# A hybrid decoder step: the first sequence's key pages two pairs to a slot, queries spread by DMA, decode softplus on ScalarE

## The chip, the cores and the metric

The kernel runs on one NeuronCore of one Trainium2 chip. The metric is the device time of one execution in microseconds (us), lower is better. A run of this kernel can be told from no change at about 1%.

## What is computed

One inference step of one layer. A prompt of 1024 tokens and a decode batch of 8 sequences with one new token each go through the same weights: adaLN-modulated RMSNorm, one input projection into eight parts, a gated short convolution beside stick-breaking attention, an output projection, a norm and the residual. All arithmetic that matters here is float32.

```python
z = q.k / 8 + b_h                            # both for the prompt (causal) and for decode
log_keep = log_sigmoid(-z)                   # = -softplus(z)
after = reverse_cumsum(log_keep) - log_keep  # sum over the later keys
a = exp(log_sigmoid(z) + after)              # the weight of a key
o = a @ v
```

For decode, each sequence's 4096 past keys and values lie in 32 pages of 128 rows by 512 floats (256 KB) in a paged pool. Page numbers come from a table, so each page is loaded by its own DMA whose address is read from the table at run time. Keys and values of 8 sequences are 512 pages, 128 MB; everything else is small beside them.

## The kernel before, in words

The prompt's projections and attention are done in four **groups** of two heads (128 channels). Group g also carries the decode work of sequences 2g and 2g+1: the scores of both against all their key pages, and the value sums of sequence 2g-1 (left from the group before) and of sequence 2g. The values of sequence 7 are left to the output stage behind the last group. Group 0 is written out, the others are passes of a loop on each engine. Every engine walks the same hand-written list of 32 **slots** per group (`SLOTS`; t in the code); semaphores tie them together, and each engine does its list strictly in order.

- **TensorE (PE).** Slots 0 to 5 project Q and K, slots 6 and 7 and a short piece behind them the prompt's values. From slot 8 on slot t handles attention unit u = t-8 (24 units of up to four 128x128 blocks): `scores(u)`, `outputs(u-4)`, a part of the remaining projections, and `turn(u-1)` (L1257), the transposes of the log weights that VectorE has finished. Decode work is put between: `spread_q` (L1216), `key_rows` (L1285), `cumulate` (L1221), `own_heads_T` (L1234), and in the slots that `quad_of` (L91) names, `page_values` (L1228): the product of four value pages with their weights, called a **quad** here. A sequence has eight quads, Q0 to Q7. Those of sequence 2g-1 stand in slots 1, 3, 5, 7, 8, 10, 12 and 14, those of sequence 2g in slots 22 to 33.
- **SyncE (SP)** issues nearly all DMAs, in order. In slot t it reads two page numbers (L342), waits until the product four pairs earlier is done, and issues the two DMAs (L350) of key **pair** t (pairs 0 to 15 belong to sequence 2g, 16 to 31 to sequence 2g+1) into a ring of four pairs; then, in a quad's slot, two value pairs into another ring of four. The slots 12 and 13 also write the prompt's values and keys out (L386, L390).
- **GpSimd (POOL)** multiplies key pair t by the query, which lies in `qb` on all 128 partitions (L513), into one of two buffers `prod`. It also does `decode_scores` (L479), `decode_softplus` (L487) and parts of the SiLU.
- **VectorE (DVE)** sums each product over the head's channels one slot later (`reduce_pair`, L956), and does `clamp` (L964), `log_weights` (L973) for the prompt's units, in each slot the log weights first, then clamps, then the reduction. It makes the query: `seq_q` (L835) picks the sequence's row, PE spreads it over the partitions with a matrix of ones (`spread_q`), and `seq_q_copy` (L842) copies it to `qb`. It also copies keys and outputs out of PSUM, clamps the decode scores (`decode_clamp`, L853), and in group 0 does `gates` (L816), whose first operation the second matmul of `gate_sums` (L1172) waits for. At a group's end it does the convolution, the norm's sums and the outputs.
- **ScalarE (ACT)** evacuates projections, computes Relu, Exp and Ln of the units and the attention weights, the SiLU steps and the decode Exp and Ln (`decode_ln`, L643), and issues the weight slices' DMAs.

The decode scores of a sequence, once all 16 pairs are in, go through `decode_scores`, a clamp at 40, Exp, Ln, `decode_softplus`, `cumulate` and `decode_log_weights` (L859) to `decode_a` (L649), which gives the weights for the quads.

## Time and profile before

| what | value |
|---|---|
| median of 3 runs | 928.55 us (921.08 to 929.78) |
| the profiled execution: its time | 918.09 us |
| its span, from first to last instruction | 916.3 us |
| PE busy | 841.5 us (92%) |
| DVE busy | 522.6 us (57%) |
| POOL busy | 366.2 us (40%) |
| ACT busy | 337.1 us (37%) |
| key and value page DMAs | 512 of 256 KB |
| first matmul of groups 1, 2, 3 | near 234, 416 and 597 us |
| output stage | from 775 us |

The shares are averages over the whole span; what limits a stretch is read from the waits in it. In rows of the trace, the number in square brackets is the time in which the engine sat idle before the piece, with the engine and tile that ended the wait. A TensorE clock of 1.00 is 2.4 GHz.

### The profile page before, as it was taken

Reading aid. Unit: us, or ns where it says so; the run is one execution under the profiler, and the core shown is the slowest. Engines: PE = TensorE matmul, PEld = TensorE weight load, DVE = VectorE, ACT = ScalarE, POOL = GpSimd, SP = SyncE. Lnnn points to the kernel's source line nnn. Section 1 sums busy time; section 2 is a strip of 40 time slices with the busy share of each in tenths; the row PEclk is TensorE's granted clock in tenths of the full one; section 3 lists DMA queues with packets and bytes.
Section 4 is the critical chain, followed back from the end, with each engine's and each line's share of the span. In section 5 each row is a group of like instructions: output and inputs, shape, how many; then the busy total and the mean of one; then the engine's idle time right before and its main releaser. Section 6 shows DMA issues by size and latency. Waiting matters only on the chain.

```text
span 916.3 us, 15549 instructions
## 1 busy us (share of the span) xinstructions
PE 841.5 (92%) x4281; PEld 491.0 (54%) x4281; DVE 522.6 (57%) x739; ACT 337.1 (37%) x649; POOL 366.2 (40%) x186
## 2 busy tenths in 40 slices
PE   0899988999999789998998899999997999899996
PEld 0456744555676355555764555657655556434442
DVE  2543498785434578854346888443578884232435
ACT  6311146653202467522025576120265641121112
POOL 0006446661084557610845776017547840100000
PEclk9989999999999899999999999999999999999999
DMA  9986744777278847764778577637786777473201
GB/s 326 330 268 207 221 146 145 230 248 238 90 231 251 271 142 235 247 197 129 233 241 277 183 233 241 203 119 240 256 263 207 241 228 250 179 237 132 72 23 48
DMA packets 128052, 189.14 MB, mean 206 GB/s; under 512 B 9680, under 2 KB 50685, under 8 KB 127952
## 3 DMA queue, kind: packets, MB, share of 16 engines
q1 hardware_dynamic: 96752, 172.27, 56.9%
q10 hardware_dynamic: 31200, 15.73, 6.1%
q8 instruction: 39, 0.64, 0.3%
q14 instruction: 61, 0.50, 0.2%
HBM read 179.49 MB, written 8.49 MB: 205 GB/s over the span
## 4 chain that ended last, share of the span: by engine, by line
PE 63%; SPq 11%; issue 9%; DVE 7%; DMA 4%; POOL 3%; ACT 2%; DVEq 0%; POOLq 0%; ACTq 0%
PE ps L1104 58%; SPq L350 5%; SPq L342 5%; PE ps L1262 3%; POOL prod L513 3%; DVE ps L984 2%; DMA ring<-in_cache_v_dram 2%; PE ps L1145 1%; DMA pages<-in_page_table_dram 1%; DVE zc L990 1%; DVE zd L960 1%; SPq L310 1%; DMA hT<-in_w_out_dram 1%; DVE xy L788 1%; DVE zc L970 1%
## 5 line engine op out<-in xcount | busy, mean ns | idle before, releaser
L513 POOL TENSOR_TENSOR prod<-ring,qb 128x1024 f32<-128x1024 f32 x128 | 306.6, 2405 | 332.7 <-DVE zd L960 146.9
L1104 PE MATMUL ps<-hT,wsl 128*128 128x344 f32 x1344 | 431.0, 462 | 4.5 <-issue 4.5
L1104 PEld LDWEIGHTS ps<-hT,wsl 128*128 128x128 f32 x1344 | 243.3, 192 | 160.1 <-issue 50.1
L960 DVE TENSOR_REDUCE zd<-prod 128x16 f32<-128x1024 f32 x128 | 155.2, 1213 | 41.1 <-POOL prod L513 41.1
L970 DVE TENSOR_SCALAR zc<-ps,bsb 128x512 f32<-128x512 f32 (+3 forms) x96 | 55.0, 613 | 90.7 <-PE ps L1104 90.2
L547 ACT ACTIVATE rise<-ps,bsh 128x512 f32<-128x512 f32 (+3 forms) x96 | 55.5, 578 | 66.9 <-DVE zc L970 66.5
L1104 PE MATMUL ps<-ring,apad 128*8 128x512 f32 x512 | 68.8, 610 | 11.6 <-DMA ring<-in_cache_v_dram 11.6
L547 ACT ACTIVATE av<-ps 128x512 f32<-128x512 f32 (+3 forms) x96 | 46.6, 486 | 86.4 <-PE ps L1262 86.0
L984 DVE TENSOR_TENSOR_SCAN ps<-rise,ps 128x512 f32<-128x512 f32 (+3 forms) x64 | 65.5, 1023 | 13.7 <-ACT ps L547 12.9
L1104 PE MATMUL ps<-hT,xy 128*128 128x512 f32 x160 | 72.1, 594 | 1.1 <-DMA hT<-in_w_out_dram 1.1
L1262 PE MATMUL ps<-ident,zc 128*128 128x128 f32 x288 | 48.5, 278 | 20.5 <-DVE zc L990 20.5
L1104 PEld LDWEIGHTS ps<-wsl,hT 128*128 128x128 f32 (+1 forms) x576 | 63.4, 181 | 6.4 <-issue 5.0
L1104 PE MATMUL ps<-wsl,hT 128*128 128x128 f32 (+1 forms) x576 | 65.9, 275 | 0.0
L1262 PEld LDWEIGHTS ps<-ident,zc 128*128 128x128 f32 x288 | 36.4, 142 | 46.7 <-DVE zc L990 28.4
L990 DVE TENSOR_TENSOR zc<-zc,ps 128x512 f32<-128x512 f32 (+3 forms) x96 | 52.9, 551 | 2.2
L1104 PEld LDWEIGHTS ps<-hT,xy 128*128 128x128 f32 x160 | 30.1, 190 | 40.4 <-issue 38.1
L547 ACT ACTIVATE sp<-zc 128x512 f32<-128x512 f32 (+3 forms) x96 | 49.6, 517 | 0.0
L547 ACT ACTIVATE ps<-sp 128x512 f32<-128x512 f32 (+3 forms) x96 | 47.5, 495 | 3.0
L1104 PE MATMUL ps<-kT,qT 64*128 64x512 f32 (+3 forms) x192 | 44.0, 535 | 1.4 <-ACT av L547 1.4
L1104 PE MATMUL ps<-av,vN 128*64 128x128 f32 x576 | 42.0, 281 | 0.0
L540 POOL TENSOR_TENSOR rs<-ss,half 128x1 f32<-128x1 f32 x8 | 4.3, 542 | 90.9 <-DVE ss L1088 90.9
L1104 PEld LDWEIGHTS ps<-av,vN 128*64 128x64 f32 x576 | 30.5, 136 | 13.3 <-issue 8.4
(215 smaller groups left out, 668.4 us busy)
## 6 DMA issues: line engine op xcount, KB each, us to landing
ring<-in_cache_k_dram SPq DMA_DIRECT2D x256, 256.0 KB, 3.0
ring<-in_cache_v_dram SPq DMA_DIRECT2D x256, 256.0 KB, 3.0
wsl<-in_w_in_dram ACTq DMA_DIRECT2D x30, 512.0 KB, 5.3
ring<-in_w_ada_dram SPq DMA_DIRECT2D x6, 2048.0 KB, 11.1
xy<-in_x_prompt_dram SPq DMA_DIRECT2D x2, 2048.0 KB, 10.1
out_dram<-oT SPq DMA_DIRECT2D x8, 512.0 KB, 3.9
ring<-in_x_prompt_dram SPq DMA_DIRECT2D x8, 512.0 KB, 6.8
hT<-in_w_out_dram SPq DMA_DIRECT2D x5, 512.0 KB, 6.2
```

What stands on the lines that cost most here:

```text
L310: sp_e.dma_start(xs, x_sample.rearrange("b l d -> (b l) d")).then_inc(small_in, 16)
L342: _, numbers = nc.values_load_multi_w_load_instructions(pages[0:1, bass.ds(seq * PAGES + (PAGES - 2 - r), 2)], engines=[mybir.EngineType.S ...
L350: sp_e.dma_start(dst[:, j, :], src).then_inc(full, 16)
L513: pool.tensor_tensor(prod[:, t % 2].rearrange("p (j c) -> p j c", j=2), kring[:, t % 4], qb[:, t // 16].unsqueeze(1).to_broadcast([P, 2, H ...
L547: nc.scalar.activation(out, in_, func, **kw).then_inc(done, 1)
L788: v.tensor_scalar(xy[:, t, :], xy[:, t, :], rs[:, t:t + 1], None, ALU.mult).then_inc(x_scaled, 1)
L960: v.tensor_reduce(zd[:, t // 16, :, r:r + 2], prod[:, t % 2].rearrange("p (j h d) -> p h j d", j=2, h=NH), AX_X, ALU.add)\
L970: v.tensor_scalar(zc[:, u % 3, lo:QC], ps[:, Z + u % 3, 0:QC - lo], bsb[:, bass.ds(2 * g + h, 1)], CLAMP, ALU.add, ALU.min).then_inc(zc_re ...
L984: v.tensor_tensor_scan(back(sums), back(rise[:, par_, lo + 1:QC + 1]), back(sums), start, ALU.add, ALU.add).then_inc(scan_done, 1)
L990: v.tensor_tensor(zc[:, u % 3, lo:QC], zc[:, u % 3, lo:QC], sums, ALU.subtract)\
L1104: return nc.tensor.matmul(out, l, r, start=start, stop=stop, skip_group_check=True)
L1262: last = nc.tensor.transpose(ps[:, Z + u % 3, P * j:P * (j + 1)], zc[:, u % 3, lo + P * j:lo + P * (j + 1)], ident[:, :])
```

## The change

- **Keys.** The first sequence's 16 pairs of a group are loaded and multiplied two to a slot in slots 0 to 7, the second's 16 pairs two in three slots from slot 8 (`pairs_at`).
- **Queries.** In group 0 one matmul sums the four partial rows of the decode queries (`query_rows`), ScalarE copies them, SyncE writes them to DRAM and waits; from there each sequence's query is loaded onto all partitions by one DMA (`load_q`). `seq_q`, `spread_q` and `seq_q_copy` go.
- **Decode softplus.** Instead of VectorE's two clamps, ScalarE takes Abs, Relu, Exp and Ln (`decode_logs`), for the first sequence of a group in slot 10.
- **Copies.** The key rows and the first half of the outputs are copied by ScalarE (`key_rows_copy`, `out_copy`). `key_rows(0)` and `key_rows(1)` move to slots 6 and 7.
- **Values.** The quads of sequence 2g-1 move to slots 1, 2, 4, 6, 7, 8, 10 and 12, those of sequence 2g to slots 18, 20, ... 32.
- **The rest** of the decode chain moves earlier and the SiLU later by some slots.

```diff
+def pairs_at(slot):
+
+    if slot < 8:
+        return (2 * slot, 2 * slot + 1)
+    i = slot - 8
+    return () if i % 3 == 2 else (16 + i - i // 3,)
+
 def quad_of(slot):
-    for parity, slots in ((1, (1, 3, 5, 7, 8, 10, 12, 14)), (0, (22, 24, 26, 28, 30, 31, 32, 33))):
+    for parity, slots in ((1, (1, 2, 4, 6, 7, 8, 10, 12)), (0, (18, 20, 22, 24, 26, 28, 30, 32))):
...
@@ sync
+            def load_q(g, k):
+                sp_e.dma_start(qb[:, k, :], q_rows[bass.ds(2 * g + k, 1), :].to_broadcast([P, HALF])).then_inc(q_full[k], 16)
...
             def body(g, first, last):
+                if not first:
+                    sp_e.wait_ge(prod_ready, 32 * g - 16)
+                    load_q(g, 0)
                 for t in range(SLOTS):
-                    numbers = pair_numbers(2 * g + t // 16, 2 * (t % 16))
-                    if not (first and t < 4):
-                        sp_e.wait_ge(prod_ready, 32 * g + t - 3)
-                    load_pair(kring[:, t % 4], cache_k, numbers, k_full[t % 4])
+                    for p in pairs_at(t):
+                        numbers = pair_numbers(2 * g + p // 16, 2 * (p % 16))
+                        if not (first and p < 4):
+                            sp_e.wait_ge(prod_ready, 32 * g + p - 3)
+                        load_pair(kring[:, p % 4], cache_k, numbers, k_full[p % 4])
+                    if first and t == 1:
+                        sp_e.wait_ge(qs_copied, 2)
+                        sp_e.dma_start(q_rows, qsP[0:NB, :]).then_inc(q_out, 16)
+                        sp_e.wait_ge(q_out, 16)
+                        load_q(g, 0)
+                        load_q(g, 1)
+                    if not first and t == 3:
+                        sp_e.wait_ge(prod_ready, 32 * g)
+                        load_q(g, 1)
...
-                    if t == 12:
+                    if t == 10:
                         sp_e.wait_ge(pj_free, PJ * g + 8)
...
-                    if t == 13:
+                    if t == 12:
                         sp_e.wait_ge(ms_free, MS * g + M_KN1 + 1)
...
@@ gpsimd
+                    for p in pairs_at(t):
+                        if p % 16 == 0:
+                            pool.wait_ge(q_full[p // 16], 16 * g + 16)
+                        pool.wait_ge(k_full[p % 4], 32 * (8 * g + p // 4 + 1))
+                        if not (first and p < 2):
+                            pool.wait_ge(red_done, 32 * g + p - 1)
...
-                    if t == 17:
+                    if t == 9:
                         decode_scores(g, 0, first)
-                        silu_min(g, 0)
-                    if t == 18:
+                    if t == 10:
                         decode_softplus(g, 0)
-                    if t in (19, 25):
-                        silu_mul(g, t // 25)
-                    if t == 23:
-                        silu_min(g, 1)
+                    if t in (19, 28):
+                        silu_min(g, t // 28)
+                    if t in (22, 31):
+                        silu_mul(g, t // 31)
@@ scalar
+            act.wait_ge(qs_ps, 2)
+            run(qsP[0:NB, :], ps[0:NB, DB, :], ACT.Copy, qs_copied)
...
-            def decode_ln(g, k):
-                act.wait_ge(d_zx, 2 * g + k + 1)
-                run(zx[:, :], zx[:, :], ACT.Exp, d_exp)
+            def decode_logs(g, k):
+                act.wait_ge(d_zb, 2 * g + k + 1)
+                run(zx[:, :], zb[:, :], ACT.Abs, d_abs)
+                run(spd[:, :], zb[:, :], ACT.Relu, d_rise)
+                act.wait_ge(d_abs, 2 * g + k + 1)
+                run(zx[:, :], zx[:, :], ACT.Exp, d_exp, scale=-1.0)
                 act.wait_ge(d_exp, 2 * g + k + 1)
                 run(zx[:, :], zx[:, :], ACT.Ln, d_ln, bias=1.0)
+
+            def key_rows_copy(g, n, first):
+                act.wait_ge(ms_full, MS * g + M_KN0 + n + 1)
+                if n == 0 and not first:
+                    act.wait_ge(group_done, g)
+                if n < 2:
+                    run(kN[:, 4 * n:4 * (n + 1), :], ps[:, MB, :].rearrange("p (t c) -> p t c", t=4), ACT.Copy, ms_free)
...
+            def out_copy(g):
+                act.wait_ge(pv_done, NU * g + 8)
+                act.wait_ge(kout, 16 * (g + 1))
+                run(oT[:, 0:QC], ps[:, OB, :], ACT.Copy, o_free)
...
                         if t == 7:
+                            key_rows_copy(g, 0, first)
                             evac(g, first, last, 8)
+                            key_rows_copy(g, 1, first)
...
+                    if t == 9:
+                        key_rows_copy(g, 2, first)
+                    if t == 19:
+                        out_copy(g)
-                    if t in (14, 15, 16):
+                    if t in (16, 17, 18):
...
-                    if t in (20, 21, 22):
+                    if t in (23, 24, 25):
...
-                    if t == 17:
-                        decode_ln(g, 0)
-                    if t == 20:
+                    if t == 10:
+                        decode_logs(g, 0)
+                    if t == 16:
                         decode_a(g, 0, first)
@@ vector
-                seq_q(g, 0)
-                seq_q_copy(g, 0)
...
                     if t > 0:
-                        reduce_pair(g, t - 1)
-                    if t == 18:
-                        out_copy(g, 0)
+                        for p in pairs_at(t - 1):
+                            reduce_pair(g, p)
                     if first and t in (6, 12):
                         gates(t // 12)
...
+                    if t == 14:
+                        decode_log_weights(0)
+                        if not first:
+                            own_heads(1)
                     if t == 16 and not first:
-                        own_heads(1)
-                    if t == 17:
-                        if not first:
-                            own_heads_copy(1)
-                        decode_clamp(0)
-                    if t == 20:
-                        decode_log_weights(0)
+                        own_heads_copy(1)
@@ tensor
+                def query_rows():
+                    pe.wait_ge(qs_copied, 1)
+                    mm(ps[0:NB, DB, :], e32[:, 0:NB], qsP[:, :], True, True).then_inc(qs_ps, 1)
...
-                    if t == 2:
-                        spread_q(0)
+                    if first and t == 0:
+                        query_rows()
+                    if t in (6, 7):
+                        key_rows(t - 6)
...
-                    if t == 19:
+                    if t == 12:
                         cumulate(0)
-                    if t in (8, 9, 10):
-                        key_rows(t - 8)
+                    if t == 8:
+                        key_rows(2)
...
-                    if t == 12:
-                        spread_q(1)
-                    if t == 17 and not first:
+                    if t == 15 and not first:
                         own_heads_T(1)
```

## Rows read from the trace of the kernel before

**Rows 1.** Waits of PE over the span: total us, times, longest us.
```profile
PE ps L1262 <- DVE zc L990: 20.5, 13, 3.7
PE ps L1104 <- DMA ring<-in_cache_v_dram: 11.6, 7, 3.7
```

**Rows 2.** The same for the output stage alone, 770 to 916 us.
```profile
PE ps L1104 <- DMA ring<-in_cache_v_dram: 2.8, 2, 1.5
```

**Rows 3.** Chain that ended last, group 2, slots 11 and 12: start, us, what.
```profile
479.65 0.47 SPq L342
...
480.90 0.33 SPq L350
481.41 4.39 DMA ring<-in_cache_v_dram
485.85 3.06 PE ps L1104 x10
```

**Rows 4.** SP's timeline in group 3: start us, us, DMA issues merged.
```profile
597.62 4.05 SPq L350 DMA_DIRECT2D ring<-in_cache_v_dram  x4
618.60 3.22 SPq L350 DMA_DIRECT2D ring<-in_cache_k_dram  x4
...
658.11 3.11 SPq L350 DMA_DIRECT2D ring<-in_cache_v_dram  x4
...
669.04 3.15 SPq L350 DMA_DIRECT2D ring<-in_cache_v_dram  x4
```

**Rows 5.** PE's timeline in group 3: quads (ring,apad) and one `key_rows`.
```profile
608.29 1.05 PE L1104 MATMUL ps<-ring,apad 128*8 128x512 f32 x8
...
648.85 1.06 PE L1104 MATMUL ps<-ring,apad 128*8 128x512 f32 x8
...
651.10 0.60 PE L1289 MATMUL ps<-ident,kT 128*128 128x128 f32 x4
...
665.29 1.06 PE L1104 MATMUL ps<-ring,apad 128*8 128x512 f32 x8 [1.02 <-DMA ring<-in_cache_v_dram]
...
675.08 1.06 PE L1104 MATMUL ps<-ring,apad 128*8 128x512 f32 x8 [0.63 <-DMA ring<-in_cache_v_dram]
```

**Rows 6.** DVE's timeline across the start of group 3.
```profile
604.13 1.22 DVE L952 TENSOR_TENSOR ssa<-ssa,gab 128x1024 f32<-128x1024 f32 x1
608.57 0.49 DVE L839 TENSOR_SCALAR om<-qsP,e 128x512 f32<-128x512 f32 x1 [3.22 <-issue]
...
618.46 1.22 DVE L960 TENSOR_REDUCE zd<-prod 128x16 f32<-128x1024 f32 x1 [2.71 <-POOL prod L513]
```

**Rows 7.** PE's groups by shape: the spreading matmuls, busy us, mean ns, idle.
```profile
L1104 PE MATMUL ps<-om,ones 128*128 128x512 f32 x16 | 8.2, 592 | 0.0
```

**Rows 8.** DVE's timeline in slot 17 of group 2.
```profile
513.29 2.33 DVE L856 TENSOR_SCALAR spd<-zb 128x256 f32<-128x256 f32 x1
```

**Rows 9.** PE's timeline at the same place.
```profile
517.86 0.66 PE L1262 MATMUL ps<-ident,zc 128*128 128x128 f32 x4 [2.64 <-DVE zc L990]
```

**Rows 10.** Costliest groups of the page: products and reductions, mean ns.
```profile
L513 POOL TENSOR_TENSOR prod<-ring,qb 128x1024 f32<-128x1024 f32 x128 | 306.6, 2405 | 332.7 <-DVE zd L960 146.9
...
L960 DVE TENSOR_REDUCE zd<-prod 128x16 f32<-128x1024 f32 x128 | 155.2, 1213 | 41.1 <-POOL prod L513 41.1
```

**Rows 11.** The page's DMA issues: KB each, median us to landing.
```profile
ring<-in_cache_v_dram SPq DMA_DIRECT2D x256, 256.0 KB, 3.0
```

**Rows 12.** POOL's timeline in group 0: its first six products.
```profile
71.25 14.19 POOL L513 TENSOR_TENSOR prod<-ring,qb 128x1024 f32<-128x1024 f32 x6 [45.36 <-DVE qb L844]
```

**Rows 13.** PE's timeline in group 0, slot 6: the second `gate_sums` matmul.
```profile
95.32 1.12 PE L1104 MATMUL ps<-ssa,e 128*128 128x512 f32 x2 [0.84 <-DVE rows L823]
```

**Rows 14.** DVE's timeline there: the first operation of `gates`.
```profile
94.58 0.68 DVE L823 TENSOR_TENSOR rows<-ps,ub 8x512 f32<-8x512 f32 x1 [7.89 <-PE ps L1104]
```

**Rows 15.** ACT's timeline in group 3: copy of the second value block.
```profile
645.61 0.60 ACT L547 ACTIVATE vN<-ps 128x512 f32<-128x512 f32 x1 [6.55 <-PE ps L1104]
```

**Rows 16.** A window behind a 3.7 us wait; the column behind POOL is the clock.
```profile
314.00:322.00 8.00, 8.00 (x29) 4.31 (x30) 1.78 (x2) 3.88 (x6) 4.73 (x2) 0.69 0.77 239
```

More of the change, by code:

```diff
@@ L65 @@
 PJ = 24
-MS = 7
-M_QB0, M_KN0, M_KN1, M_KNS, M_QB1, M_CUM0, M_CUM1 = range(MS)
+MS = 5
+M_KN0, M_KN1, M_KNS, M_CUM0, M_CUM1 = range(MS)
 PARTS = [(t, 0, t + 1) for t in range(4)]
@@ L203, in stick_breaking_mixer @@
         ms_full = sem("ms_full"); ms_free = sem("ms_free")
-        qsel_ready = sem("qsel_ready")
+        q_out = sem("q_out"); q_full = [sem(f"q_full{k}") for k in range(2)]
         z_full = sem("z_full"); zc_ready = sem("zc_ready"); exp_done = sem("exp_done")
@@ L236, in stick_breaking_mixer @@
         stN = qb[0:2 * NB, 1, :].rearrange("p (r c) -> p r c", c=P)
-        cT = zb[:, :].rearrange("p (k c) -> p k c", k=KT)
+        cT = apad[:, :, :]
         bb = ub[:, 2:2 + D]
@@ L392, in body @@
                 load_quad(g, first, SLOTS)
-                load_quad(g, first, SLOTS + 1)
             run_groups(sp_e, body)
@@ L702, in body @@
                 decode_a(g, 1, first)
+                act.wait_ge(o_free, g + 1)
                 act.wait_ge(ob_ready, g + 1)
@@ L833, in gates @@
                     v.wait_ge(ssa_zero, 1)
-            def seq_q(g, k):
-                if k == 0 and isinstance(g, int):
-                    v.wait_ge(qs_copied, 1)
-                v.tensor_scalar(qsel[:, :], qsP[:, :], e32[:, bass.ds(2 * g + k, 1)], None, ALU.mult)\
-                    .then_inc(qsel_ready, 1)
-            def seq_q_copy(g, k):
-                v.wait_ge(ms_full, MS * g + (M_QB1 if k else M_QB0) + 1)
-                v.tensor_copy(qb[:, k, :], ps[:, MB, :]).then_inc(ms_free, 1)
             def body(g, first, last):
@@ L926, in body @@
                 lk(v.scalar_tensor_tensor(hcb[:, 0:SEQ], ub[:, 0:SEQ], tap(0), hcb[:, 0:SEQ], ALU.mult, ALU.add))
-                out_copy(g, 1)
+                out_copy(g)
                 own_heads(0)
@@ L991, in log_weights, with out_copy @@
                     .then_inc(lw_ready, 1)
-            def out_copy(g, c):
-                v.wait_ge(pv_done, NU * g + (8 if c == 0 else NU))
-                if c == 0:
-                    v.wait_ge(kout, 16 * (g + 1))
-                v.tensor_copy(oT[:, QC * c:QC * (c + 1)], ps[:, OB, :]).then_inc(o_free if c == 0 else ob_ready, 1)
-                if c == 1:
-                    v.wait_ge(ob_ready, g + 1)
+            def out_copy(g):
+                v.wait_ge(pv_done, NU * (g + 1))
+                v.wait_ge(o_free, g + 1)
+                v.tensor_copy(oT[:, QC:2 * QC], ps[:, OB, :]).then_inc(ob_ready, 1)
+                v.wait_ge(ob_ready, g + 1)
             run_groups(v, body)
@@ L1214, in misc_ready @@
                         pe.wait_ge(ms_free, MS * g + n)
-                def spread_q(k):
-                    misc_ready(M_QB1 if k else M_QB0)
-                    pe.wait_ge(qsel_ready, 2 * g + k + 1)
-                    mm(ps[:, MB, :], ones[:, :], qsel[:, :], True, True).then_inc(ms_full, 1)
+                def query_rows():
+                    pe.wait_ge(qs_copied, 1)
+                    mm(ps[0:NB, DB, :], e32[:, 0:NB], qsP[:, :], True, True).then_inc(qs_ps, 1)
                 def cumulate(k):
```

48 lines of the change are left out of this document (14 added, 34 removed).

## The prediction

> **What bounds the kernel now.** I began with PE's waits, since PE is busy 841.5 of the span's 916.3 us: only what PE computes, or waits for, moves the end. Of its idle time 20.5 us are waits for VectorE's log weights and 11.6 us waits for value pages [rows 1], of which 2.8 us lie in the output stage [rows 2]; so 8.8 us in the groups. The chain says what the value pages wait for: not for memory but for SP. Link follows link of reading two page numbers and issuing [rows 3] until one landing, 4.4 us, ends PE's wait. SP's timeline prices it: between the first key DMA at 618.60 and the first DMA of Q6 at 658.11 lie 17 pairs (K4 to K12 and Q2 to Q5) [rows 4], **2.32 us a pair**, with no pause beyond the reading of numbers. So in slots 4 to 14 SP is full, and PE touches its limit twice, at Q6 by 1.02 and at Q7 by 0.63 us [rows 5]. The last DMA of Q6 is issued near 660.9 and of Q7 near 671.9 (a run's start plus its length less one issue of 0.33); they reach PE 4.4 and 3.2 us later [rows 4, 5].
>
> SP stands idle from 601.7 to 618.6 [rows 4], because key pair 4 waits for product 0, which waits for the query: VectorE begins the group at 608.57, yet the first reduction comes at 618.46 [rows 6].
>
> **Removed.** (1) The spreading matmuls: sixteen instructions, 8.2 us [rows 7], all in PE's order. `query_rows` adds one such matmul, 1.0. Net **-7.2**. (2) VectorE's waits: the longest of each group sits where the first clamp of decode takes 2.33 us [rows 8] and PE idles 2.64 behind it [rows 9]. The clamps, the copies of keys and of half the outputs, and the query work leave VectorE, and of 24 reductions in slots 8 to 31 at 1.2 us [rows 10] eight move to slots where it has nothing else. I keep 4.0 of the 20.5 (1.5 behind `gates` in group 0, the rest where ScalarE's SiLU moves to): **-16.5**; bounds -8 and -20.5. (3) The old waits for value pages, **-8.8**, replaced below. (4) Slow clock behind such waits: after the 3.7 us wait the granted clock was 0.69 over 8 us [rows 16], so 8 x 0.31 = 2.5 us lost; with two shorter ones I take **-5** (bounds -2.5 and -7.5).
>
> **Added: the value pages in groups 1 to 3.** I walk group 3 by its own clock.
> - Products 0 and 1 need only pages, query and two free buffers, so they are done before the boundary; SP then has K4, K5, Q0 and Q1 out. Product 2 needs the first reduction, which can start at 608.6 [rows 6]. Reduction 1.2 plus product 2.4 [rows 10] plus handoffs: SP resumes with K6 at **612.4**, 6.2 earlier than now and two pairs ahead.
> - But by Q7 it must now issue K6 to K19 and Q2 to Q7: 14 + 12 = 26 pairs, where before it had K4 to K14 and Q2 to Q7, 23. The last DMA goes out 25 pitches, 0.5 for the pair's second issue, and 0.8 for the values' write and the second query load later: 670.2 at a pitch of 2.26 (the 4.52 us or so that two pairs take at best: a run of 3.11 plus 1.4 for the next numbers), 671.7 at 2.32. With 3.2 to 4.4 for landing it reaches PE between 673.4 and 676.1. That is the moment at which it does now (675.08).
> - PE wants it at slot 12 instead of 14. Without any wait it would be there at 664.3: from Q0 at 608.29 to the quad of slot 8 are 40.6 us [rows 5], less one spreading matmul, plus one more quad (these cancel), plus two `key_rows` of 0.6 moved ahead, 41.8; from there to slot 12's quad 665.29 - 1.02 - 648.85 = 15.4, less those 1.2: 14.2.
> - So PE is 9.1 to 11.8 us late; I take 10.3 in each of three groups: **+31** (bounds 27 and 35). The same recursion puts the waits at Q2 (slot 4), Q5 (slot 8) and Q7, some 4, 2 and 3 us. Group 0 has no such quads.
> The second half of a group is safe: 12 key and 16 value pairs, 65 us of SP's time in over 100.
>
> **Added elsewhere.** (5) Group 0's gates. Its first product stays near 71.3 [rows 12]: the query now goes by ScalarE copy, a write, a wait and a load behind K0 to K3, roughly 64 plus two landings of 3.0 [rows 11] and issues. Before its slot-6 `gates` VectorE now takes reductions 10 and 11 too. Product 11 ends 12 x 2.37 later (14.19 for six), at 99.7; reduction and the gate operation of 0.68 [rows 14] make 101.6. PE would start its second matmul there at 95.3 [rows 13] plus 0.6: **+5.7** (bounds 3 and 8). (6) `key_rows(1)` in slot 7 waits for ScalarE's copies of values and of the first key rows, 0.6 each [rows 15] and handoffs: 1.4 a group, in groups 1 to 3 within the lateness above, so **+1.4** for group 0. (7) `out_copy` on ScalarE follows the projection at slot 19's end, PE has the next scores before it needs it: 0 to 0.6 a group, I take 0.3, **+1.2**. (8) Slow clock behind the new waits, 1.5 in each group: **+6** (bounds 0 and 10).
> Costed at nothing: ScalarE's four decode operations of 256 columns, each under the 0.6 of rows 15, on an engine busy 37% (uncovered, 2 us a sequence); load_q, one issue, in (5) and the walk; the decode chain, `cumulate` in slot 12 coming, by the walk above, some 8 us after its input; products, no longer near PE's path except by `gates`.
>
> The TensorE clock in one place more. The row shows 0.69 of 2.4 GHz, that is part of the window at 1.2, behind a 3.7 us wait for a page [rows 16].
> The Trainium skill ("TensorE: Matmul & The Clock Gate", section "HAM oscillation — how this bites in real kernels") says that PE waiting on a DMA between bursts starts the next burst at the low clock each time; this row agrees. It speaks against the change, which trades short waits for long ones. Without (4) and (8) the sum would be 1 lower.
>
> **Sum.** Removed 7.2 + 16.5 + 8.8 + 5 = 37.5; added 31 + 5.7 + 1.4 + 1.2 + 6 = 45.3. Net **+7.8 us**, 918.1 to 925.9 for the profiled execution. The median shown, 928.55, is 10.5 above that execution; on it the same sum gives **936**.
>
> **Rivals.**
> - A, the forecast: SP's pitch binds in slots 2 to 12. For it: SP is the chain there now [rows 3], and the pitch is one of issuing. Own range 926 to 946.
> - B, faster. The pages come in time: SP gets further ahead than I have it, the point being whether K6 goes out before about 602 instead of 612. Then the 31 and its 4.5 of slow clock fall away, `key_rows` costs 1.4 in four groups (+4.2): 7.8 - 31 - 4.5 + 4.2 = -23.5, 905. Against: two product buffers hold product 2 to the first reduction, and that to VectorE's loop start [rows 6].
> - C, a wash on the faster side: landing times of 3.0 [rows 11], the short pitch and all VectorE waits gone: 27 for 31, 20.5 for 16.5, less slow clock (3): 7.8 - 4 - 4 - 3 = -3, 925.
> - D, ScalarE becomes the late engine around slots 16 to 25, where SiLU, `decode_a` and the output copy meet: two waits of 1.3 a group more, +10: 946. Against: 37% busy, and SiLU had its crowd before.
> - E, the query's way through DRAM is slow: every us behind 71.3 is one more at the gates; 5 us gives 941.
>
> **Chances.** A 0.48, B 0.19, C 0.17, D 0.10, E 0.06. A measurement here tells about 1%, 9.3 us, from no change. A splits in two at 938: 0.26 within, 0.22 slower; C is within but for 0.02; B is faster; D and E are slower but for 0.02. Faster 0.21, same 0.43, slower 0.36. Range: 911 to 946 leaves out most of B (0.13) and the far end of D and A (0.07).
>
> **What will show it.** In the trace after: SP issuing without pause from K6 to Q7 at 2.3 us a pair; K6 some 4 us behind VectorE's first reduction; PE waits for value pages at slots 4, 8 and 12 of groups 1 to 3, 25 us or more in sum instead of 8.8; waits for log weights under 6; one wait of 5 to 6 at the second `gate_sums` matmul of slot 6, near 100 us; no group of spreading matmuls. I am wrong if the pair takes well under 2.26, if SP runs past K6 before VectorE's loop start, or if PE's waits for value pages stay under 15.

## The result, and the profile after

The changed kernel takes **931.05 us** (median of 20 runs, 925.66 to 940.84); the kernel before, run beside it, 924.92 (20 runs, 915.72 to 931.28). The ratio is **1.0081, 95% interval 1.0059 to 1.0102**: about 7.5 us slower (6.1 by the two medians), within the 1% that I called no change. The forecast was +7.8 us. Its absolute figure, 936, was added to a median of three runs, 928.55; the median of twenty is 3.6 lower.

The profiled execution of after has a span of 929.7 us and took 931.5, close to its median. That of before, 918.1, lies 6.8 below the median of its 20 runs, so the difference of the two spans, 13.4 us, is larger than the one that the medians show. Part of that is the clock: the mean granted clock was 0.985 in before's profiled execution and 0.972 in after's, where the median of after's executions is 0.973 and those of the kernel before on three other chips are 0.974 to 0.980. The 13.4 us split into 3.0 us of PE busy time (841.5 to 844.5) and 10.4 us of PE idle time. From the page:

```profile
span 929.7 us, 15511 instructions
PE 844.5 (91%) x4267; PEld 493.1 (53%) x4267; DVE 496.3 (53%) x691; ACT 349.2 (38%) x682; POOL 362.1 (39%) x186
PE 50%; SPq 15%; issue 15%; DMA 7%; POOL 5%; ACT 4%; DVE 3%; ACTq 0%; POOLq 0%; DVEq 0%
```

The last line is the chain that ended last, by engine: SP's queue and "issue" have 30% of it, where they had 20%. VectorE lost 26 us of work and PE's work by count is smaller, and yet the span is longer. PE's waits over the span (total us, times, longest) say what for; they answer to [rows 1]:

```profile
PE ps L1120 <- DMA ring<-in_cache_v_dram: 24.4, 13, 6.1
PE ps L1120 <- DVE rows L876: 6.4, 2, 5.6
PE ps L1278 <- DVE zc L1008: 5.9, 7, 1.9
PE ps L1305 <- ACT oT L572: 4.7, 4, 1.2
PE ps L1120 <- ACT av L572: 4.3, 5, 1.0
PE ps L1120 <- issue: 2.1, 3, 1.1
PE ps L1120 <- DMA ring<-in_w_ada_dram: 1.3, 2, 0.9
PE ps L1120 <- ACT oT L572: 1.1, 4, 0.3
```

Waits for VectorE's log weights fell from 20.5 to 5.9 us, as the change could have it. Waits for value pages rose from 11.6 to 24.4: 23.1 of them in groups 1 to 3 (6.0, 9.8 and 7.3), 1.3 in the output stage. New are the gates (+4.8), `key_rows` behind ScalarE (L1305, +4.7) and prompt weights behind ScalarE (`av`, +2.9).

SP's timeline in group 2 (start us, us, DMA issues merged), from K6 to the last value block, answers to [rows 4]:

```profile
434.34 3.46 SPq L359 DMA_DIRECT2D ring<-in_cache_k_dram  x4
438.09 0.33 SPq L369 DMA_DIRECT2D qb<-q_rows  x1
439.85 3.10 SPq L359 DMA_DIRECT2D ring<-in_cache_k_dram  x4
444.37 3.11 SPq L359 DMA_DIRECT2D ring<-in_cache_v_dram  x4
448.91 7.61 SPq L359 DMA_DIRECT2D ring<-in_cache_k_dram  x8
457.95 4.11 SPq L359 DMA_DIRECT2D ring<-in_cache_v_dram  x4
...
492.18 3.12 SPq L359 DMA_DIRECT2D ring<-in_cache_v_dram  x4
```

From K6's first DMA to Q7's last (492.18 + 3.12 - 0.33 = 494.97) are 60.6 us; less 0.5 and 0.8 as in the forecast, that is 2.37 us for each of 25 pitches. The row of four pairs, 7.61 us, holds no pause (three pitches of 2.26 and 0.84 for the last two issues); the excess over 2.26 comes from pauses such as the 0.35 us in the row of 3.46, and from single issues that took longer, 0.99 us in the row of 4.11. Piece by piece the chain shows what a pair is made of when nothing waits:

```profile
468.99 0.47 SPq L351
469.49 0.15 SPq L351
469.75 0.15 SPq L351
470.24 0.33 SPq L359
470.75 0.33 SPq L359
471.25 0.47 SPq L351
```

One load of two page numbers (0.47), register work on each (0.15), two DMA issues (0.33), small gaps: 471.25 - 468.99 = **2.26 us**, and in this stretch all of it is on the chain. PE's timeline in group 2 shows the other end, and answers to [rows 5]:

```profile
428.67 1.06 PE L1120 MATMUL ps<-ring,apad 128*8 128x512 f32 x8
...
451.06 1.90 PE L1120 MATMUL ps<-ring,apad 128*8 128x512 f32 x8 [6.08 <-DMA ring<-in_cache_v_dram]
...
475.54 0.66 PE L1305 MATMUL ps<-ident,kT 128*128 128x128 f32 x4 [1.18 <-ACT oT L572]
...
481.00 1.05 PE L1120 MATMUL ps<-ring,apad 128*8 128x512 f32 x8 [1.46 <-DMA ring<-in_cache_v_dram]
...
497.82 1.17 PE L1120 MATMUL ps<-ring,apad 128*8 128x512 f32 x8 [1.72 <-DMA ring<-in_cache_v_dram]
```

The first row is Q0, the last Q7, in slot 12. The longest wait is the one at Q2, in slot 4; its eight matmuls then take 1.90 us instead of 1.06. The same happens in group 3, where the longest wait is again at Q2, in a window behind the wait of 4.74 us there (the column behind POOL is the granted clock):

```profile
627.00:635.00 8.00, 3.94 (x14) 2.28 (x12) 4.48 (x4) 0.46 (x1) 8.00 (x4) 1.00 0.75 253
635.00:643.00 8.00, 7.32 (x19) 3.57 (x20) 2.44 (x2) 0.00 (x0) 5.54 (x4) 0.57 0.76 219
```

Mean clock 0.57 of 2.4 GHz over the 8 us behind the wait, so most of them at 1.2 GHz. The Trainium skill ("TensorE: Matmul & The Clock Gate", section "HAM oscillation — how this bites in real kernels") says that a burst behind a DMA wait starts at the low clock; the row agrees. It does not hold for every wait here: behind the 1.46 us at 481.00 the eight matmuls take 1.05 us, as they do without a wait.

### The profile page after: what moved, and what is told of

It reads as the page before. It is cut to its first block, busy times and chain, and to the rows that moved or that the text cites. A ratio compares the mean times of both kernels' runs of the same rounds, so it can differ in the third digit from the quotient of the medians.

```text
span 929.7 us, 15511 instructions
## 1 busy us (share of the span) xinstructions
PE 844.5 (91%) x4267; PEld 493.1 (53%) x4267; DVE 496.3 (53%) x691; ACT 349.2 (38%) x682; POOL 362.1 (39%) x186
## 4 chain that ended last, share of the span: by engine, by line
PE 50%; SPq 15%; issue 15%; DMA 7%; POOL 5%; ACT 4%; DVE 3%; ACTq 0%; POOLq 0%; DVEq 0%
PE ps L1120 47%; SPq L351 7%; SPq L359 7%; POOL prod L539 5%; PE ps L1278 3%; DMA ring<-in_w_ada_dram 3%; DMA ring<-in_cache_k_dram 2%; DMA ring<-in_cache_v_dram 1%; SPq L319 1%; DVE zc L988 1%; DVE ps L1002 1%; DMA hT<-in_w_out_dram 1%; ACT sp L572 1%; ACT rise L572 1%; ACT av L572 0%
## 5 line engine op out<-in xcount | busy, mean ns | idle before, releaser
L539 POOL TENSOR_TENSOR prod<-ring,qb 128x1024 f32<-128x1024 f32 x128 | 301.8, 2388 | 255.3 <-DVE zd L978 167.2
L1120 PE MATMUL ps<-ring,apad 128*8 128x512 f32 (+1 forms) x608 | 85.2, 641 | 25.7 <-DMA ring<-in_cache_v_dram 24.4
L1002 DVE TENSOR_TENSOR_SCAN ps<-rise,ps 128x512 f32<-128x512 f32 (+3 forms) x64 | 65.6, 1025 | 30.1 <-ACT ps L572 29.4
L1120 PEld LDWEIGHTS ps<-wsl,hT 128*128 128x128 f32 (+1 forms) x576 | 66.0, 185 | 7.6 <-issue 4.0
L1120 PE MATMUL ps<-wsl,hT 128*128 128x128 f32 (+1 forms) x576 | 68.4, 280 | 0.0
L1120 PEld LDWEIGHTS ps<-ring,apad 128*8 128x8 f32 (+1 forms) x608 | 11.8, 105 | 52.1 <-DMA ring<-in_cache_v_dram 26.7
```

The source lines that it names most:

```text
L539: pool.tensor_tensor(prod[:, p % 2].rearrange("p (j c) -> p j c", j=2), kring[:, p % 4], qb[:, p // 16].unsqueeze(1).to_broadcast([P, 2, H ...
L1002: v.tensor_tensor_scan(back(sums), back(rise[:, par_, lo + 1:QC + 1]), back(sums), start, ALU.add, ALU.add).then_inc(scan_done, 1)
L1120: return nc.tensor.matmul(out, l, r, start=start, stop=stop, skip_group_check=True)
```

## The experiments

Two theories went in. **S**: SP's program holds the value pages (26 page pairs between the first reduction and slot 12, at 2.26 us of issuing each). Against it: the value blocks' new slots alone, the new order on VectorE, or ScalarE's turn ahead of `key_rows`. Each experiment is the changed kernel with one edit unless it says otherwise, and is compared with runs of the kernel before on the same chip. The table at the end has all of them.

**1. The third value block ahead of two key pairs.**

```diff
+                    if not first and t == 3:
+                        load_quad(g, first, 4)
                     for p in pairs_at(t):
...
-                    load_quad(g, first, t)
+                    if first or t != 4:
+                        load_quad(g, first, t)
```

> The changed kernel, but in groups 1 to 3 SP issues the two value pairs of Q2 before key pairs 6 and 7, in the pause at the group's start. Nothing else moves, no byte is saved. Theory S (SP's issue pitch of 2.26 us a pair sets when value pages arrive): Q2's wait (2.6, 6.1 and 4.7 us in groups 1 to 3) goes, K6 goes out 1 to 2 us later, everything behind Q2 some 2.9 us earlier: waits for value pages fall from 24.4 to about 13 us, time 7 to 11 us less than the changed kernel, near or slightly below the kernel before. Theory M (memory or landing limits the pages): the same bytes queue up in another order, time within 2 us of the changed kernel.

Measured: 921.37 us, ratio 0.9982 (0.9953 to 1.0011): the loss is gone, and the time is where S put it. PE's waits for value pages in the changed program's slots, group 2:

```profile
458.14 1.06 PE L1123 MATMUL ps<-ring,apad 128*8 128x512 f32 x8 [1.57 <-DMA ring<-in_cache_v_dram]
476.21 1.90 PE L1123 MATMUL ps<-ring,apad 128*8 128x512 f32 x8 [4.48 <-DMA ring<-in_cache_v_dram]
```

The wait at Q2 is gone and the next blocks, Q3 and Q5, are late instead; the sum falls from 24.4 to 17.9 us, not to 13. Moving an issue inside a full queue moves the wait, and here it also shortens it.

**2. Gates ahead of the reductions, in VectorE's slots 6 and 12.**

```diff
+                    if first and t in (6, 12):
+                        gates(t // 12)
                     if t > 0:
                         for p in pairs_at(t - 1):
                             reduce_pair(g, p)
-                    if first and t in (6, 12):
-                        gates(t // 12)
```

> The changed kernel, but VectorE does the gates of group 0 ahead of that slot's reductions instead of behind them. Theory G (two reductions stand before the operation that PE's second gate matmul waits for): the 5.6 us wait goes to about 0, with 1 us of slow clock behind it; time 5 to 7 us less than the changed kernel. Rival: PE's next stop (slot 7 or 8 of group 0, waiting for the clamp behind late reductions) takes it back; the wait goes but the time stays within 2 us.

Measured: 928.77, ratio 1.0053 (1.0023 to 1.0084). The wait for `rows` fell from 6.4 to 1.6 us as it was meant to, and the waits for log weights rose from 5.9 to 9.0:

```profile
PE ps L1278 <- DVE zc L1008: 9.0, 8, 3.1
...
PE ps L1120 <- DVE rows L876: 1.6, 2, 0.8
```

Only about 0.3% came back, which the intervals of the two ratios do not separate from nothing.

**3 and 4. Constant page numbers, in the changed kernel and in the kernel before.** The same edit in both:

```diff
-                _, numbers = nc.values_load_multi_w_load_instructions(
-                    pages[0:1, bass.ds(seq * PAGES + (PAGES - 2 - r), 2)], engines=[mybir.EngineType.SP],
-                    min_val=0, max_val=cache_k.shape[1] - 1)
-                return numbers
+                return (r, r + 1)
```

> The changed kernel with page numbers that are constants of the program instead of being read from the page table: the same number and size of DMAs, other addresses. It leaves out the page table lookup, so decode attends to other pages. Theory S: an issue pair takes about 0.9 to 1.2 us of SP instead of 2.26, so waits for value pages in groups 1 to 3 fall from 23 to under 5 us and the time by 25 to 35 us, to 896 to 906. Theory M: the pages still arrive at the pace of memory; at most 8 us less.

> The kernel before with constant page numbers, as e3; it leaves out the page table lookup. Theory S: only its 8.8 us of value page waits in the groups and some 4 us of slow clock go, 8 to 14 us less than before, so that the changed kernel with constant numbers (e3) is 5 to 15 us faster than this one: the change gains once SP's pitch is out of the way. Theory M: within 5 us of the kernel before, and e3 slower than this by as much as the changed kernel is slower than before.

Measured: changed **906.18** (902.4 to 908.15), before **902.84** (901.57 to 905.46), where before with its table took 922.6 on this chip. S is borne out in the size: about 25 us off the changed kernel, at the edge of what was expected, and value waits down to 8.0, where I had said under 5. Faster memory is not the reason, though the addresses are others: the median time from a value page's issue to its landing rose from 3.0 to 4.2 us in the changed kernel and from 3.0 to 4.4 in the kernel before (their pages' DMA rows, the changed kernel first):

```profile
ring<-in_cache_v_dram SPq DMA_DIRECT2D x256, 256.0 KB, 4.2
ring<-in_cache_v_dram SPq DMA_DIRECT2D x256, 256.0 KB, 4.4
```

But the second half of the expectation was wrong. The change does not gain once the pace is gone; its median is 3.3 us above, though the runs of the two overlap, so that a small loss is not told from none. The changed kernel's waits:

```profile
PE ps L1117 <- DMA ring<-in_cache_v_dram: 8.0, 3, 3.5
PE ps L1275 <- DVE zc L1005: 5.9, 7, 2.0
PE ps L1302 <- ACT oT L569: 4.7, 4, 1.2
PE ps L1117 <- DVE rows L873: 4.4, 2, 3.6
PE ps L1117 <- ACT av L569: 4.2, 5, 1.0
```

and before's, with the same numbers:

```profile
PE ps L1259 <- DVE zc L987: 20.5, 13, 3.7
...
PE ps L1101 <- DMA ring<-in_cache_v_dram: 0.6, 1, 0.6
```

The 8.0 us are three waits, one at Q2 in each group. SP's timeline in group 2 of the changed kernel, K8 and K9 and then Q2, shows why:

```profile
430.11 3.52 SPq L356 DMA_DIRECT2D ring<-in_cache_k_dram  x4
433.76 2.05 SPq L356 DMA_DIRECT2D ring<-in_cache_v_dram  x4
```

Four issues take 1.75 us where nothing holds them (the same timeline, Q3). K8 and K9 take 3.52: SP stands in their wait for products, with Q2 queued behind. So the change has two faults in SP's program, its pace and its order.

**5. One key pair a slot again; the rest of the change stays.** Value blocks, decode chain and SiLU go back to their old slots with it, and the queries by DMA, the decode softplus and the copies on ScalarE remain.

```diff
 def pairs_at(slot):
-    if slot < 8:
-        return (2 * slot, 2 * slot + 1)
-    i = slot - 8
-    return () if i % 3 == 2 else (16 + i - i // 3,)
+    return (slot,)
...
-    for parity, slots in ((1, (1, 2, 4, 6, 7, 8, 10, 12)), (0, (18, 20, 22, 24, 26, 28, 30, 32))):
+    for parity, slots in ((1, (1, 3, 5, 7, 8, 10, 12, 14)), (0, (22, 24, 26, 28, 30, 31, 32, 33))):
...
```

> The changed kernel's parts without its early keys: one key pair to a slot for both sequences, value quads, decode chain and SiLU in the slots of the kernel before; queries by DMA, decode softplus and copies on ScalarE, and key_rows in slots 6 and 7 stay. Theory S: with the query loaded ahead, SP issues K4, K5 and Q2 in the pause at the group's start and needs only 19 pairs from K6 to Q7, due two slots later than in the changed kernel: waits for value pages in the groups fall from 23 to under 2 us, the gate wait from 5.6 to under 1, waits for log weights stay at 5 to 12. Time 20 to 28 us below the kernel before, near 898. Rival M (the value pages are late because of memory, or ScalarE's new work is what costs): waits for value pages stay over 6 us, or PE's waits for ScalarE grow; time within 8 us of the kernel before.

Measured: **905.65** (901.26 to 913.0), ratio 0.9804 (0.9749 to 0.9858). So the other parts of the change are worth some 18 us, and the packing of the slots, with the moves of value blocks, decode chain and SiLU that came with it, costs more than all of that. Experiment 7 takes the first eight value blocks by themselves; the decode chain and SiLU were not taken apart from the keys. The time is short of the 20 to 28 us that I expected, and value waits were 10.4 us over the span, 8.4 of them in the groups, not under 2; the largest in each group is Q7 in slot 14, 1.18, 3.19 and 2.71 us. The gates' wait is back at 1.6, and PE's busy time falls to 832.5 us.

**6. The same, with four page numbers read by one load for each value block, and the first key rows copied ahead of the second value block.**

```diff
+            def four_numbers(seq, r):
+                _, numbers = nc.values_load_multi_w_load_instructions(
+                    pages[0:1, bass.ds(seq * PAGES + (PAGES - 4 - r), 4)], engines=[mybir.EngineType.SP],
+                    min_val=0, max_val=cache_k.shape[1] - 1)
+                return numbers[2:4], numbers[0:2]
...
-                        evac(g, first, last, t)
                         if t == 7:
                             key_rows_copy(g, 0, first)
+                        evac(g, first, last, t)
+                        if t == 7:
...
```

`load_quad` takes the numbers of its two pairs from `four_numbers`.

> e5 with two mends: ScalarE copies the first key rows ahead of the second value block in slot 7 (PE's 1.2 us wait a group at key_rows(1) goes), and SP reads the four page numbers of a quad in one load instead of two. If each wait of key_rows is PE's own time, 4 to 5 us less than e5, near 894; the number reading gives nothing more where SP is no longer the bound. The rival for the first mend: the wait is hidden behind a later one and the time stays within 1.5 us of e5.

Measured: **887.67** (886.36 to 888.51), ratio **0.9598** (0.9552 to 0.9644). I had expected 4 to 5 us less than the last one and got 18. A value block's four issues take 1.88 us instead of 3.11 and need one load of 0.30 us instead of two of 0.47. With the reading of four numbers counted in, a block takes 3.62 us in experiment 10 (435.57 to 439.19 in group 2, one block's first issue to the next one's), where two pairs took 4.52. SP's timeline (group 2):

```profile
458.25 1.88 SPq L363 DMA_DIRECT2D ring<-in_cache_v_dram  x4
```

The value waits are down from 10.4 to 1.3 us and the `key_rows` waits from 4.7 to none; these 13.8 us are nearly all of the 14.9 between the two spans (899.5 and 884.6). The two edits were not run apart, so the split between them is read from the waits only. Of the six executions of experiment 5 the profiled one was the shortest, which is why the spans differ by less than the medians.

**7. Only the first eight value blocks back to their old slots, two key pairs a slot kept.**

```diff
-    for parity, slots in ((1, (1, 2, 4, 6, 7, 8, 10, 12)), (0, (18, 20, 22, 24, 26, 28, 30, 32))):
+    for parity, slots in ((1, (1, 3, 5, 7, 8, 10, 12, 14)), (0, (18, 20, 22, 24, 26, 28, 30, 32))):
```

> The changed kernel with only the quads of sequence 2g-1 put back to slots 1, 3, 5, 7, 8, 10, 12, 14, keys still two pairs to a slot. Theory S: Q1 now stands behind K6 and K7, so SP has 29 pairs from K6 to Q7 instead of 26, 7 us more, but PE wants Q7 8 us later; waits for value pages fall only a little, from 23 to 15 to 20 us, time 2 to 9 us less than the changed kernel: early keys and not the quads' slots are what costs. Rival Q (the quads' earlier slots alone cost the time): waits fall to the 9 us of the kernel before and the time by 15 us or more.

Measured: 929.0, ratio 1.007 (1.0038 to 1.0101): no better. The value waits even rise, from 24.4 to 30.1 us:

```profile
PE ps L1120 <- DMA ring<-in_cache_v_dram: 30.1, 12, 6.3
```

With later slots PE wants the pages later, but in SP's program they also stand behind more key pairs. The rival (the slots alone) falls; that the waits would shrink to 15 or 20, and the time by 2 to 9 us, was wrong too.

**8. Only the first key rows copied ahead**, the second edit of 6.

> The changed kernel, but in slot 7 ScalarE copies the first key rows ahead of the second value block. PE's wait at key_rows(1), 1.18 us in each of four groups, goes. Theory S: in groups 1 to 3 PE then waits that much longer for the next quad, which SP's pitch times, so the time falls by 1 to 2 us only (group 0). Rival: all four waits come back as time, 4.7 us less.

Measured: 928.76, ratio 1.005 (1.0019 to 1.0082). The `key_rows` waits fell from 4.7 us to none and the value waits rose from 24.4 to 28.8. With SP behind, what was removed ahead of the value blocks came back as waits for them. The time alone could not tell: the interval overlaps that of the changed kernel.

**9. The kernel before, with the four numbers of 6 for each value block.** The edit is `four_numbers`, called by `load_quad`.

> The kernel before, with one edit: SyncE reads the four page numbers of a block of four value pages in one load instead of two. Constant numbers took 20 us off the kernel before, and this reading together with an earlier key copy took 18 off the one-pair-per-slot version of the change. Theory (SyncE's pace holds the kernel before as well): at least half of those 20 us, 903 to 914 on a before of 923, waits for value pages in the groups (8.8) nearly gone and the granted clock up. Rival (what the last experiment gained came from its own arrangement): at most the 8.8 us of value waits that the kernel before has, 914 to 920.

Measured: **908.29** (907.11 to 910.09), ratio 0.9808 (0.9763 to 0.9854): some 18 us by the ratio, 19 by the medians, from one edit in the kernel before, nearly the whole of what constant numbers gave. No value wait is left in the groups, and its six runs spread over 3 us, where those without the edit spread over 13 or more on this chip.

**10. The changed kernel, four numbers read at once**, for the value blocks and for slots 0 to 7.

```diff
+                    both = four_numbers(2 * g, 4 * t) if t < 8 else None
                     for p in pairs_at(t):
-                        numbers = pair_numbers(2 * g + p // 16, 2 * (p % 16))
+                        numbers = both[p % 2] if t < 8 else pair_numbers(2 * g + 1, 2 * (p % 16))
...
```

> The changed kernel with four page numbers read in one load, for each block of value pages and for each of the slots 0 to 7 with two key pairs; nothing else moves. Theory (the change loses by SyncE's pace between the seventh key pair and the seventh value block): value waits fall from 24.4 to 8 to 12 us, the remaining ones at the third block as with constant numbers, and the time comes to 906 to 914. But with the same reading the kernel before should be still 2 to 6 us below it, since 4.7 for the key rows, 4.2 behind ScalarE and the third block's place in SyncE's program stay. Rival (the change pays once the pace is cut): below the kernel before with the same reading.

Measured: **912.06** (910.68 to 913.64), ratio 0.9852 (0.9806 to 0.9898). In group 2 the stretch from K6 to the end of Q7 shrinks from 60.6 to 53.4 us (477.75 + 1.91 - 0.33 - 425.89):

```profile
425.89 3.20 SPq L366 DMA_DIRECT2D ring<-in_cache_k_dram  x4
...
477.75 1.91 SPq L366 DMA_DIRECT2D ring<-in_cache_v_dram  x4
```

Value waits fall from 24.4 to 12.0 us and PE's busy time from 844.5 to 835.8. In group 2 one value wait stays, at Q2:

```profile
441.38 1.06 PE L1131 MATMUL ps<-ring,apad 128*8 128x512 f32 x8 [2.69 <-DMA ring<-in_cache_v_dram]
```

This is what was expected. And the kernel before with fours for its value blocks (9) is 3.8 us faster on the same chip; the six runs of each do not overlap.

**11. The same, with the third block early (1) and the key rows first (8).**

> The same as the last, and also the third value block issued ahead of the seventh and eighth key pairs, and the first key rows copied ahead of the second value block. Theory: the third block's 8 us and the key rows' 4.7 go too, so 8 to 12 us below the last, 895 to 904, and then below the kernel before with the same reading, by the 7.2 us of removed spreading products. Rival (the waits move to the next block, as they did when each was mended alone): within 3 us of the last.

Measured: **902.34** (899.75 to 904.9), ratio 0.9748 (0.9701 to 0.9794): 9.7 us less than the last and 6.0 less than 9, again without overlap of the runs. (9 reads its key numbers in twos; 12 shows, in another arrangement, that fours for keys gain nothing.) Value waits are 10.2 us in eleven pieces of at most 1.3, so their sum hardly fell, but none is long:

```profile
PE ps L1135 <- DMA ring<-in_cache_v_dram: 10.2, 11, 1.3
```

PE is busy 831.9 us here against 835.8, and the `key_rows` waits are gone. With these three edits the change gains; each of 1 and 8 alone, at the old pace, had moved the wait on. But the packing still costs: version 6, with one pair a slot, is at a ratio of 0.9598 against 0.9748 here, some 14 us, and its value waits are 1.3 us against 10.2. So pace and order in SP's program, as far as they were mended, are not the whole price of the earlier deadlines.

**12. Version 6 with the key numbers in fours too.**

> The best version so far (one key pair in a slot, value blocks by one load of four numbers, first key rows copied ahead; 887.7 us) with the key pairs' numbers too read four at a time, every second slot. Theory: its value waits are down to 1.3 us, so SyncE's pace ends no wait that costs, and the time stays within 2 us of 887. Rival: key pages still hold the products behind, and 3 to 6 us more go (882 to 885).

Measured: 889.31 (886.58 to 889.78), ratio 0.9597 (0.9552 to 0.9642): the same as 6. SP's pace costs nothing more there.

| version | median us | ratio to before (95% interval) | value waits us | PE busy us |
|---|---|---|---|---|
| changed | 931.05 | 1.0081 (1.0059 to 1.0102) | 24.4 | 844.5 |
| 1 third block early | 921.37 | 0.9982 (0.9953 to 1.0011) | 17.9 | 839.2 |
| 2 gates first | 928.77 | 1.0053 (1.0023 to 1.0084) | 25.0 | 844.7 |
| 3 changed, constant numbers | 906.18 | 0.9799 (0.9756 to 0.9841) | 8.0 | 839.1 |
| 4 before, constant numbers | 902.84 | 0.9771 (0.9731 to 0.981) | 0.6 | 841.5 |
| 5 one pair a slot | 905.65 | 0.9804 (0.9749 to 0.9858) | 10.4 | 832.5 |
| 6 as 5, fours for values, keys first | 887.67 | 0.9598 (0.9552 to 0.9644) | 1.3 | 831.0 |
| 7 old value slots | 929.0 | 1.007 (1.0038 to 1.0101) | 30.1 | 839.9 |
| 8 key rows first | 928.76 | 1.005 (1.0019 to 1.0082) | 28.8 | 842.2 |
| 9 before, fours for values | 908.29 | 0.9808 (0.9763 to 0.9854) | 1.2 | 844.4 |
| 10 changed, fours | 912.06 | 0.9852 (0.9806 to 0.9898) | 12.0 | 835.8 |
| 11 changed, fours, 1 and 8 | 902.34 | 0.9748 (0.9701 to 0.9794) | 10.2 | 831.9 |
| 12 as 6, all fours | 889.31 | 0.9597 (0.9552 to 0.9642) | 1.2 | 832.4 |

## Why the prediction was right, point by point

Rival A, the forecast, holds: +7.5 us by the ratio against +7.8. The mechanism it named is in the trace, and experiments 3, 5 and 10 show its price. But the total is closer than its terms: waits for value pages were put too high, slow clock and some small waits too low, and that these nearly cancelled is luck.

- **K6 and the pitch.** Forecast: K6 3.8 us behind VectorE's first reduction, 2.26 to 2.32 us a pair. Measured: in group 2 the first reduction starts at 430.48 and K6 goes out at 434.34, 3.9 later; the pair is 2.26 with nothing to wait for and 2.37 over the whole stretch.

```profile
430.48 2.35 DVE L978 TENSOR_REDUCE zd<-prod 128x16 f32<-128x1024 f32 x2 [3.17 <-issue]
```

- **Lateness at Q7**, forecast 10.3 us a group. PE's natural time from Q0's matmuls to Q7's is 56.0 by the forecast's rows. In group 2 they lie 497.82 - 428.67 = 69.15 apart, so 13.1 late; group 1 gives 11.2 and group 3 12.3: 36.6 in sum. The forecast's 31 with its 4.5 of slow clock is 35.5.
- **But as waits** these are only 23.1 us for value pages and 3.5 for `key_rows` in groups 1 to 3, 26.6 where I had 31. Most of the rest of the lateness is PE working slowly: in the windows 247 to 314, 428 to 498 and 614 to 683, from Q0 to Q7, the granted clock is 0.95, which is 9 us lost in 180 of work. I said that value waits of 25 us or more in sum in these groups would show the step right; they came to 23.1, just short. The term was mis-sized: waits by 4.4 too high, the clock too low. The places, slots 4, 8 and 12, were right; the sizes were not: I had some 4, 2 and 3, and group 2 shows 6.1 at slot 4, 1.5 at slot 8, 0.5 at slot 10 and 1.7 at slot 12.
- **Slow clock**, forecast -5 + 6 = +1 net. By the two profiles, the stretches just named lose 9 us to the clock, and the like ones of before (250 to 318, 430 to 500 and 608 to 676) 4. Over the whole span PE's busy time rose by 3.0 although 7.2 us of spreading matmuls had gone: the same work took 10.2 us longer, which would be a miss of 9. But that compares two executions, and before's had a high clock. An estimate for the medians: PE's busy time times the clock, that is its work at full clock, is 828.9 us in before and 820.9 in after, 8 less. At before's median clocks of 0.974 to 0.980 the busy time is 846 to 851 us, at after's 0.973 it is 844. So the lower clock took back 1 to 6 of the 8 us, where I had +1, and the miss of 9 is mostly the choice of executions. By the same estimate PE's idle time rose from 75 to 86 us, and 11 less 2 to 7 is 4 to 9, around the measured 7.5.
- **Spreading matmuls**, -7.2: no group of them is left and one is added. **VectorE's waits**, -16.5: the waits for log weights fell by 14.6, to 5.9 where I said under 6. What I had kept behind `gates` is in the next term.
- **Gates**, +5.7: +4.8. The wait sits at the named matmul, and the forecast had VectorE done at 101.6:

```profile
100.15 2.08 PE L1120 MATMUL ps<-ssa,e 128*128 128x512 f32 x2 [5.60 <-DVE rows L876]
```

- **`key_rows(1)`**, 1.4 a group: 1.18 in each. **`out_copy`**, 0.3 a group: 1.1 in four.
- **Not forecast**: 2.9 us more behind ScalarE's prompt weights (`av`: from 1.4 to 4.3, none over 1.04). It is rival D in small: one wait of about 1 us in each group, where D had 2.6 us a group. Rival E did not come: the query's rows go out at 63.56 and both loads follow at 66.11, and the gates came sooner than forecast.
- **Rival B** (pages in time) did not come: K6 went out 3.9 us behind the first reduction, as forecast, and not before the group's start. That experiment 5 lands at 905.65, B's 905, is a coincidence: it is another arrangement, and 10.4 us of value waits are left in it.

Sum by the spans: V pages +12.8, `key_rows` +4.7, gates +4.8, `av` +2.9, `out_copy` +1.1, the ada weights +1.0, log weights -14.6, issue -2.4 make +10.3 of idle time; spreading -7.2 and slower work +10.2 make +3.0 of busy time.

One step of my thinking behind it did fail, and only experiments 3 and 4 showed it. I took SP's pace for the whole of the loss. The forecast has the pace cost before 8.8 + 5 = 13.8 us and after 31 + 6 = 37, so 23 more, and the rest of the change gain 15. Cutting the pace takes 20 us off the kernel before and 25 off the changed one, 5 more, and what is left of the change does not gain: it loses 3 to 4 us (3.3 not clear of the spread, 3.8 in experiments 9 and 10), until the order of SP's program is mended as well (experiment 11). With the packing taken out whole, as in experiment 5, the forecast's split fits better: 18 us gained by the rest, some 26 lost by the packing.

**Why more than the waits came back.** Before's value waits are 11.6 us in the profiled execution, and taking them away brought its median down by 18 to 20. The clocks on record account for the difference. PE's busy time times the granted clock is nearly the same in before's profile (828.9) and in those of experiments 4 and 9 (828.0 and 827.5), so the busy time of an execution that was not profiled can be estimated from its clock, and the rest of its span is idle time. By this estimate PE is idle 75 us (70 to 81) in 48 executions of before, with clocks of 0.971 to 0.985. In experiment 4 it is idle 60 us, at a median clock of 0.986 where before had 0.979 on that chip: 14 us less idle and some 6 by the clock. In experiment 9 it is 65 us at 0.983, where before had 0.974: 9 less idle and 9 by the clock.

**Open.** That the clock was higher with the waits gone is on record; whether short waits bring it down by themselves, and how, is not shown. Nor was it tried which of the moves that came with the packing (decode chain, SiLU, second half's value blocks) costs part of the 14 us that are left between experiments 6 and 11.

## What to carry to other kernels

Where one queue issues every load, count its instructions between the event that lets it go on and the moment at which the last load is wanted, and price the whole loop body, the reading of addresses too, before moving any deadline earlier: here packing two key pairs in a slot, with the moves that came with it, cost over 25 us in a change whose other parts were worth 18, and 14 us of it stayed when pace and order were mended. A wait for such a queue moves to the next block when one block is mended; cut the pace first, then the order, and then ask whether the early deadline is worth having. Look at the granted clock of the profiled execution before setting its busy time against another's. A kernel whose runs scatter widely may be telling that a queue is just barely keeping up; here that is a guess, drawn from one kernel before and after one edit.

## What the runs showed that I had not expected

- Reading **four page numbers by one load takes less than reading two**: 0.30 us against 0.47 (medians of 88 and 80 loads in the profile of experiment 10, min/median/max in ns, then first and last start):

```profile
L351 SPq TENSOR_LOAD <-pages x80: 468/475/2061, 99.2 to 832.2; - x80
L358 SPq TENSOR_LOAD <-pages x88: 295/299/507, 54.8 to 727.4; - x88
```

  The Trainium skill ("DMA: Bandwidth & Descriptors", section "🔬 Latency and other measured facts") gives such a load a floor of about 600 ns and says that the compiler unrolls four times by default to amortize it. Both rows are below that figure; that reading four numbers together pays is what experiments 9 and 10 show. Why the load of four is the shorter one no run here tells.
- This one edit is worth 18 to 19 us (2%) in the kernel before, in which PE shows only 11.6 us of waits for value pages.
- A pair of profiles can mislead about the clock. PE's busy time in experiment 9's profile is no lower than in before's (844.4 and 841.5), as if the clock had gained nothing. But before's profiled execution had a clock of 0.985, near the top of its range, and experiment 9's had 0.980, the lowest of its six; by the medians on that chip, 0.974 and 0.983, PE's busy time fell by some 9 us (an estimate, as above).
